# The term eps times sum squared of an attention norm, spread over 64 columns on TensorE instead of on VectorE

**Trace summary.** The page is one execution under the profiler, slowest core; times in us unless marked ns, Lnnn a source line. Parts: engine busy times, 40 slices in busy tenths (PEclk is TensorE's granted clock), DMA queues, the critical chain, the costliest instruction groups (busy, mean ns, idle before and its releaser), DMA issues.

```text
span 1267.4 us, 18007 instructions
## 1 busy us (share of the span) xinstructions
PE 1132.0 (89%) x6629; PEld 855.9 (68%) x6629; DVE 630.1 (50%) x904; ACT 533.1 (42%) x802; POOL 217.8 (17%) x256
## 2 busy tenths in 40 slices
PE   4999999999998999998887999999989988989960
PEld 4999988899996666666665886655655555555530
DVE  7322233334335556655567985554455444445526
ACT  8112132044335444544444765545445544445520
POOL 4000001130300111001123222222222212222210
PEclk8999999999999999999998999999999999999995
DMA  9420004523004333222187899999999999999868
GB/s 262 101 68 1 1 34 151 181 103 118 18 1 126 92 84 84 84 80 72 42 324 291 335 384 385 421 427 399 401 394 379 408 397 405 398 395 386 361 250 358
DMA packets 66249, 291.53 MB, mean 230 GB/s; under 512 B 10696, under 2 KB 36328, under 8 KB 53648
## 3 DMA queue, kind: packets, MB, share of 16 engines
q1 hardware_dynamic: 48176, 243.38, 50.5%
q0 software_dynamic: 16720, 42.65, 9.0%
q10 hardware_dynamic: 1296, 4.72, 0.9%
HBM read 270.62 MB, written 37.92 MB: 243 GB/s over the span
## 4 chain that ended last, share of the span: by engine, by line
PE 60%; DMA 20%; ACT 7%; DVE 6%; issue 6%; SPq 1%; DVEq 0%; ACTq 0%; POOLq 0%
DMA wu<-in_w_up 16%; PE ps L1002 9%; PE ps L1004 9%; PE ps L1003 9%; PE ps L1342 4%; PE ps L1294 4%; PE ps L1296 4%; PE ps L1295 4%; PE ps L1115 3%; PE ps L1083 2%; PE ps L1097 2%; DMA y<-expert_rows 2%; PE ps L1308 2%; PE ps L1283 2%; DVE probs L2026 1%
## 5 line engine op out<-in xcount | busy, mean ns | idle before, releaser
L2078 DVE TENSOR_TENSOR wu_low<-wu,wu_high 128x2048 fp32r<-128x2048 f32 x36 | 81.1, 2286 | 57.3 <-ACT wu_high L1628 57.3
L1308 PE MATMUL ps<-wu,xa 128*64 128x512 f32 x224 | 102.1, 598 | 0.0
L1308 PE MATMUL ps<-wg,xa 128*64 128x512 f32 x224 | 102.1, 598 | 0.0
L1628 ACT ACTIVATE wd_high<-wd 128x2048 fp32r<-128x2048 f32 x36 | 66.8, 1905 | 79.7 <-DMA wd<-in_w_down 77.9
L2078 DVE TENSOR_TENSOR wd_low<-wd,wd_high 128x2048 fp32r<-128x2048 f32 x36 | 81.2, 2287 | 34.7 <-ACT wd_high L1628 34.4
L1628 ACT ACTIVATE wu_high<-wu 128x2048 fp32r<-128x2048 f32 x36 | 66.9, 1907 | 69.8 <-DMA wu<-in_w_up 69.8
L2078 DVE TENSOR_TENSOR wg_low<-wg,wg_high 128x2048 fp32r<-128x2048 f32 x36 | 81.0, 2289 | 20.9 <-ACT wg_high L1628 20.9
L1002 PE MATMUL ps<-uh,w_high 128*128 128x342 f32 (+1 forms) x256 | 87.5, 342 | 3.1 <-DVE ul L1762 3.1
L1004 PE MATMUL ps<-uh,w_low 128*128 128x342 f32 (+1 forms) x256 | 87.3, 341 | 0.0
L1003 PE MATMUL ps<-ul,w_high 128*128 128x342 f32 (+1 forms) x256 | 87.3, 341 | 0.0
L1628 ACT ACTIVATE wg_high<-wg 128x2048 fp32r<-128x2048 f32 x36 | 66.9, 1907 | 25.6 <-DMA wg<-in_w_gate 24.5
(11 more groups left out here) (370 smaller groups left out, 2878.8 us busy)
## 6 DMA issues: line engine op xcount, KB each, us to landing
wg<-in_w_gate SPq DMA_DIRECT2D x32, 2048.0 KB, 17.0
wu<-in_w_up SPq DMA_DIRECT2D x32, 2048.0 KB, 19.1
wd<-in_w_down SPq DMA_DIRECT2D x32, 2048.0 KB, 20.3
u_rows<-u POOLq DMA_DIRECT2D x16, 512.0 KB, 6.3
y<-expert_rows SPq DMA_DIRECT2D x16, 512.0 KB, 12.1
raw_c<-in_w_in SPq DMA_DIRECT2D x5, 1024.0 KB, 5.5
xin<-in_x SPq DMA_DIRECT2D x8, 512.0 KB, 8.3
zx<-in_x POOLq DMA_DIRECT2D x4, 1024.0 KB, 6.7
```

The costliest lines, as they stand in the source:

```text
L1308: last = mm(ps[HALF * n:HALF * (n + 1), 7, :], xa[:, k, :], raw[m][:, 1, k, :], start=(k == 0), stop=(k == KT - 1))
L1628: A(flat_half(wh[m][:, :, :], n), flat_half(raw_kf(m, s), n), ACT.Copy).then_inc(w_high[m], 1)
L2078: return V.tensor_tensor(flat_half(wl[m][:, s, :, :], n), flat_half(raw_kf(m, s), n), flat_half(wh[m][:, :, :], n).bitcast(F32), ALU.subtr ...
```

**Starting point.**

| what | value |
|---|---|
| time, median of three | 1270.09 us (1268.89 to 1271.43) |
| profiled execution | 1268.89 us, span 1267.4 us |
| PE busy over the span | 1132.0 us (89%) |
| DVE busy over the span | 630.1 us (50%) |
| ACT busy over the span | 533.1 us (42%) |
| 385 to 646 us (attention): norm's transposing matmuls, L1128 | 9.8 us busy, 64 records |
| the same stretch: mean square matmuls, L1131 | 8.3 us busy, 16 records |
| the same stretch: products with v, L1115 | 27.2 + 26.9 us busy, 704 records |
| the same stretch: squares of the sums on DVE, L1879 | 5.5 us busy, 8 records |
| 700 to 1260 us (experts) | PE busy 491.38 us, DMA share 0.95 |

**Reference program.**

```python
def rms_norm(x, g):
    xf = x.astype(jnp.float32)
    y = xf * lax.rsqrt(jnp.mean(xf * xf, axis=-1, keepdims=True) + EPS)
    return (y * g.astype(jnp.float32)).astype(x.dtype)
...
        p = jax.nn.softmax(s, axis=-1)
        return jnp.einsum('bhqk,bkhd->bqhd', p.astype(v.dtype), v)
...
    attn = forgetting_attention(q, k, v, log_f)
    attn = rms_norm(attn, attn_out_g.reshape(ATTN_HEADS, HEAD_DIM)).reshape(Bsz, T, ATTN_WIDTH)
...
    h = h + jnp.concatenate([attn, conv], axis=-1) @ w_out
    h = h + hierarchical_moe(rms_norm(h, g_ffn), w_rg, b_rg, w_re, b_re, w_gate, w_up, w_down)
```

**Patch.** The tile of eps times l squared is 8 columns wide instead of 512. A new job N turns it on TensorE into 8 rows of 128, and VectorE copies these out of PSUM. Job M then multiplies four constant selection matrices (8 x 128, ones where a column belongs to a head) with these 8 rows, in place of the four matmuls of the wide tile against the identity. N stands at place "a" of the step in which M stands at "d", and first in the tail, and it takes a turn in the shared banks, so that the banks of the jobs behind it in the tail are exchanged. The selection matrices are made by GpSimd at the start. The product with v takes only the 16 rows of the meta tokens for the first key block, and the zeros in v are no longer written.

```diff
--- before.py
+++ after.py
@@ -104,10 +104,10 @@
     return PAIRS * r + PAIRS + 2
 
 
-PE_EXTRA = {(0, "d"): "M", (1, "c"): "W0", (1, "d"): "W1", (2, "c"): "U0", (2, "d"): "U1",
+PE_EXTRA = {(0, "a"): "N", (0, "d"): "M", (1, "c"): "W0", (1, "d"): "W1", (2, "c"): "U0", (2, "d"): "U1",
             (3, "c"): "L", (3, "d"): "LT", (5, "b"): "G"}
 META_STEP = UNITS - PAIRS - 2
-DVE_EXTRA = {(-1, "d"): "SQ", (0, "a"): "O", (1, "a"): "A", (1, "b"): "AL", (1, "d"): "W0",
+DVE_EXTRA = {(-1, "d"): "SQ", (0, "a"): "O", (0, "b"): "N", (1, "a"): "A", (1, "b"): "AL", (1, "d"): "W0",
              (2, "a"): "W1", (2, "b"): "U2", (2, "d"): "U0", (3, "a"): "U1", (3, "d"): "L", (4, "a"): "LT",
              (4, "d"): "RT", (5, "c"): "G", (6, "c"): "GT"}
 FOLLOWS = {"G": "S"}
@@ -121,9 +121,9 @@
 
 
 R7, R6 = NT - 1, NT - 2
-PE_TAIL = [("M", R7), ("W0", R7), ("G", R6), ("W1", R7), ("FIRST", R6), ("U0", R7), ("U1", R7), ("L", R7),
+PE_TAIL = [("N", R7), ("M", R7), ("W0", R7), ("G", R6), ("W1", R7), ("FIRST", R6), ("U0", R7), ("U1", R7), ("L", R7),
            ("LT", R7), ("G", R7), ("CNT", 0), ("FIRST", R7), ("KIND", 0)]
-DVE_TAIL = [("O", R7), ("LT", R6), ("A", R7), ("AL", R7), ("RT", R6), ("GL", 0), ("W0", R7),
+DVE_TAIL = [("O", R7), ("N", R7), ("LT", R6), ("A", R7), ("AL", R7), ("RT", R6), ("GL", 0), ("W0", R7),
             ("G", R6), ("W1", R7), ("HOT", R6), ("U2", R7), ("FIRST", R6), ("S", R6), ("GT", R6), ("U0", R7), ("U1", R7), ("GL", 1),
             ("L", R7), ("LT", R7), ("RT", R7)]
 ACT_TAIL = [("ASQ", R7), ("ARS", R7), ("AH", R7), ("GH", 0), ("GE", R6), ("URS", R7), ("U0", R7)]
@@ -133,7 +133,7 @@
             ("FIRST", R7): 3, ("KIND", 0): 6}
 
 XJOBS = [job for u in range(UNITS + 2) for place in "abcd" for job in extras_at(PE_EXTRA, u, place)]
-XJOBS.insert(XJOBS.index(("M", META_STEP // PAIRS - 1)), ("MS", NT - 1))
+XJOBS.insert(XJOBS.index(("N", META_STEP // PAIRS - 1)) + 1, ("MS", NT - 1))
 TAIL_FROM = len(XJOBS)
 XJOBS += PE_TAIL + [("PLACE", 0)]
 XTURN = {job: n for n, job in enumerate(XJOBS)}
@@ -231,7 +231,9 @@
         blockones = small("blockones", [P, P])
         iota128 = small("iota128", [P, P])
         ones64 = small("ones64", [P, P], F32R)
-        l2 = small("l2", [P, H, HD])
+        sel = small("sel", [H, CT, P])
+        l2 = small("l2", [P, H])
+        l2T = small("l2T", [H, P])
         wr = small("wr", [P, KT, WC])
         gattnT = small("gattnT", [P, CT])
         gconvT = small("gconvT", [P, CT])
@@ -768,12 +770,16 @@
             nc.gpsimd.affine_select(out=ident[:], in_=ident[:], compare_op=ALU.not_equal, fill=1.0, base=0,
                                     pattern=[[-1, P]], channel_multiplier=1).then_inc(consts, 1)
             for tile_, value in ((maskf, 0.0), (tri, 1.0), (tris, 1.0),
-                                 (ones, 1.0), (one_b, 1.0), (blockones, 0.0),
+                                 (ones, 1.0), (sel, 0.0), (one_b, 1.0), (blockones, 0.0),
                                  (lf, 0.0), (fz, 0.0), (wr, 0.0), (br_b, NEG)):
                 then(nc.gpsimd.memset(tile_[:], value))
             then(nc.gpsimd.affine_select(out=maskf[:], in_=maskf[:], compare_op=ALU.is_ge, fill=NEG, base=0,
                                          pattern=[[-1, P]], channel_multiplier=1))
 
+            then(nc.gpsimd.affine_select(out=sel[:].rearrange("h c (r d) -> h c r d", r=2),
+                                         in_=sel[:].rearrange("h c (r d) -> h c r d", r=2),
+                                         compare_op=ALU.not_equal, fill=1.0, base=0,
+                                         pattern=[[-2, CT], [-1, 2], [0, HD]], channel_multiplier=1))
             then(nc.gpsimd.affine_select(out=tri[:], in_=tri[:], compare_op=ALU.is_ge, fill=0.0, base=0,
                                          pattern=[[1, P]], channel_multiplier=-1))
             then(nc.gpsimd.affine_select(out=tris[:], in_=tris[:], compare_op=ALU.is_gt, fill=0.0, base=0,
@@ -790,7 +796,6 @@
             then(nc.gpsimd.iota(lim[:], pattern=[[P, 7]], base=P, channel_multiplier=0,
                                 allow_small_or_imprecise_dtypes=True))
             then(nc.gpsimd.memset(prev[:, 0, :], 0.0))
-            then(nc.gpsimd.memset(v[:, NT, :], 0.0))
             nc.gpsimd.memset(tab[:], NOWHERE).then_inc(consts, 1)
 
             slow = dict(allow_slow_non_contiguous=True)
@@ -1108,12 +1113,12 @@
                         pe.wait_ge(pt_out[odd], turns_before(u + 1, odd))
                 n = i + 2
                 for j in range(n * part // parts, n * (part + 1) // parts):
-                    t = (j - 1) % (NT + 1)
+                    r, t = (META, NT) if j == 0 else (P, j - 1)
                     for a in range(2):
                         h = 2 * c + a
                         m = a * n + j
-                        last = mm(ps[HD * a:HD * (a + 1), OB, P * c:P * (c + 1)], v[:, t, HD * h:HD * (h + 1)],
-                                  pT[u % 2][:, P * m:P * (m + 1)], start=(j == 0), stop=(j == n - 1))
+                        last = mm(ps[HD * a:HD * (a + 1), OB, P * c:P * (c + 1)], v[0:r, t, HD * h:HD * (h + 1)],
+                                  pT[u % 2][0:r, P * m:P * (m + 1)], start=(j == 0), stop=(j == n - 1))
                 if part == parts - 1:
                     last.then_inc(pv_done, 1)
 
@@ -1122,11 +1127,13 @@
                 if x_before(job):
                     pe.wait_ge(x_used, x_before(job))
                 b0 = x_bank(job)
-                if kind == "M":
+                if kind == "N":
                     pe.wait_ge(l2_ready, i + 1)
+                    last = nc.tensor.transpose(ps[0:H, b0, 0:P], l2[:, :], ident[:, :])
+                elif kind == "M":
+                    wait_x_used(pe, ("N", i))
                     for c in range(CT):
-                        mm(ps[:, b0, P * c:P * (c + 1)], l2[:, 2 * c:2 * c + 2, :].rearrange("p h d -> p (h d)"),
-                           ident[:, :], start=(c == 0), stop=False)
+                        mm(ps[:, b0, P * c:P * (c + 1)], sel[:, c, :], l2T[:, :], start=(c == 0), stop=False)
                     pe.wait_ge(asq_ready, i + 1)
                     last = mm(ps[:, b0, :], blockones[:, :], asq[:, :], start=False, stop=True)
                 elif kind in ("W0", "W1"):
@@ -1874,14 +1881,18 @@
                 if kind == "SQ":
                     dve.wait_ge(probs_ready, 2 * PAIRS * (i + 1))
                     if i:
-                        wait_x_made(dve, ("M", i - 1))
-                    sums_ = bc(rowsum[:, i % 2, :], [P, H, HD])
-                    V.scalar_tensor_tensor(l2[:, :, :], sums_, EPS, sums_, ALU.mult, ALU.mult).then_inc(l2_ready, 1)
+                        wait_x_made(dve, ("N", i - 1))
+                    V.scalar_tensor_tensor(l2[:, :], rowsum[:, i % 2, :], EPS, rowsum[:, i % 2, :], ALU.mult,
+                                           ALU.mult).then_inc(l2_ready, 1)
                 elif kind == "O":
                     dve.wait_ge(pv_done, PAIRS * (i + 1))
                     if i:
                         dve.wait_ge(aT_ready, i)
                     V.tensor_copy(ot[:, :], ps[:, OB, :]).then_inc(o_taken, 1)
+                elif kind == "N":
+                    job = ("N", i)
+                    wait_x_made(dve, job)
+                    V.tensor_copy(l2T[:, :], ps[0:H, x_bank(job), 0:P]).then_inc(x_used, 1)
                 elif kind == "A":
                     dve.wait_ge(rsa_ready, i + 1)
                     if i:
```

**Effect.** New time over old: 1.0051, so slower.

| | before | after |
|---|---|---|
| median | 1269.60 us (20 runs) | 1275.31 us (20 runs) |
| profiled execution's span | 1267.4 us | 1273.7 us |
| PE busy over the span | 1132.0 us | 1142.1 us |
| mean granted clock of the profiled execution | 0.973 | 0.968 |

The ratio is 1.0051, with a 95% interval of 1.0040 to 1.0063: the change costs 5.7 us by the medians, where 2.0 us were forecast. Two of the changed kernel's 55 executions took 1900.79 and 4342.81 us; they are in no figure here, and their cause is open.

What follows compares the result with a forecast made beforehand. The prediction took TensorE to bound the attention stage. Seven blocks at 0.3 us for the added transpose gave 2.1 us, the rest nothing or hidden; put down as +2.0 us, this gave 1272.1 us, range 1268.7 to 1275.5.

Steps and rivals of the forecast that it cites:

- I count no time for rows: Attention blocks' norm matmuls and product with v: fewer contracted rows, same number of columns, so no time change.
- The added transpose: On TensorE between the scores and the probabilities' transposes: 0.3 us a block, 2.1 us over seven blocks.
- TensorE bounds the stage: Attention stage: the chain of waits runs through TensorE's scores, transposes, products with v and norm matmuls; nothing there gets shorter.
- the shorter squares on VectorE: Norm's squares shrink from a 0.68 us operation to a tiny one; VectorE idled 0.58 us behind it, so no gain.
- the new copy: VectorE's added copy, about 0.28 us like the logits' copy, falls into idle time.
- in the last block: The norm's four matmuls wait for two drains, moving the projection about 0.9 us, hidden by VectorE's 1.16 us weight wait.
- The way to the other side: First block's output copy released about 0.5 us sooner, new transposes hidden in gaps: 1268.5 us; faster by over 0.2%: 0.09.

**Why the prediction was wrong.**

**The main cause.** The kernel became 5.7 us slower because matmuls that contract 8 or 16 rows now stand ahead of matmuls of 128 rows, and TensorE stops for 0.14 to 0.19 us at each such step back to 128. The change with all its new jobs, but with every one of these matmuls filled up to 128 rows, took 1270.73 us against 1270.84 us before (ratio 0.9997, 0.9983 to 1.0011). With the norm's matmuls at 8 rows and the rest at 128 it took 1276.69 us (ratio 1.0047, 1.0030 to 1.0064). With nothing but the product with v brought from 128 to 16 rows the old kernel took 1273.22 us (ratio 1.0030, 1.0017 to 1.0043). The two parts add up to more than the whole (5.9 + 2.4 us by the medians), and the first was timed in six runs only. The stops themselves are some 3.7 us of the 5.7; for the rest see the clock below.

**The step that failed** is the prediction's "I count no time for rows": it took a matmul's cost from its columns alone. For one matmul that holds (the 8-row matmuls have a median record of 270 ns, the 128-row ones 275). It doesn't hold for the matmul behind it. The unchanged mean-square matmul, which follows the norm's four, went from 0.88 to 1.07 us in the chain of waits when these had 8 rows, and back to 0.88 when they had 128. A block's products with v run in four units of two halves each; the half that holds the 16-row key block went from 0.81 to 0.95 us, and two such halves of a block lie on the chain. Together that is 0.19 + 2 x 0.14 = 0.47 us a block.

The Trainium skill gives a mechanism that fits: "TensorEngine Tiling (Array Packing)", section Tiling Modes, under Key Properties, says that changing the tiling mode, not just the tile, drains the TensorE. By that rule the price would come with the change of mode and not with the number of rows; the runs agree, with 0.95 us for the half unit at 16 rows and at 64, and 0.19 us in either direction when 8 and 128 rows alternated. No record here names a mode, so that the steps in rows are changes of mode isn't shown.

**The added transpose** was priced at 0.3 us a block, seven times. It costs 0.05: 0.20 us of its own, but it takes over the start-up that the seven transposes of probabilities behind it paid before (they take 0.77 instead of 0.92 us). So the forecast of 7 x 0.3 = 2.1 us, put down as 2.0, had the right sign and more than half of the slowing per block (0.3 forecast, 0.5 measured at full clock) from the wrong term. That is luck: the term that was priced is nearly nothing, and the one put at nothing is nearly all. The measured 1275.31 us lies just inside the stated range, which ended at 1275.5; most of the chance (0.57) had been on a change within 0.2%, and it was 0.51%.

**What was left out: the clock.** The four block lengths that both profiles have at full clock grew by 0.50 to 0.67 us, most by 0.50 to 0.53, and seven of those are some 3.7 us of the 5.7. In the profiled execution behind the first block TensorE ran about 10 us at half clock (granted 0.50, the 1.2 GHz level), against about 3 us before. The mean granted clock over all runs was 0.968 for the changed kernel (53 runs) and 0.970 for the old one (25 runs); as an estimate from the unrounded means, 0.9678 and 0.9697, that is about 5 us more at half clock, worth up to 2.6 us, and the gaps leave about 2. More steps in rows do bring on more such stretches: with 8 and 128 rows alternating in the norm the kernel took 1291.76 us and had a mean clock of 0.960, with the same order at 128 rows 1273.00 us and 0.969, and behind the third block's norm a drop to 0.50 followed the alternation only in the first. That the few steps of the change itself do so isn't shown: with 16 rows in the product with v alone the profiled execution had the full clock (1.00) all through the attention stage, and one profile of each kernel says little, since the half-clock stretches lie in different places (one near 565 us was in the old kernel's profile and not in the new one's).

**What held.** TensorE bounds the stage; the shorter squares on VectorE brought nothing (it idled 1.10 us behind them instead of 0.58); the new copy fell into idle time; and in the last block the norm's matmuls now wait 0.80 us for a drain, put off the mean square by 0.78 us, and this vanished behind the first expert weights, as forecast. Before, the chain of waits ran through their arrival and reached the squares of the next norm 14.00 us behind the last output copy; now it runs through the norm and reaches them at 13.87 us.

**The way to the other side** that the prediction named, a gain from the earlier output copy in the first block, didn't come. The copy does start 0.08 us behind the start of the squares instead of 0.60, but TensorE now waits for the squares instead (1.15 us before the new transpose, where it had waited 1.26 us for the output copy). The 1268.5 us named for this case don't follow from its 0.5 us either, which from 1270.09 give 1269.6.

**What to carry to other kernels.**

Cutting the contracted rows of a few matmuls in a stream of 128-row ones saves nothing and can cost 0.14 to 0.19 us at each step, also when half the rows stay. A step that falls on a place where TensorE stops anyway, as here where the columns of the weights change from 64 to 128, added nothing. Where the operand can be filled up with zeros once, as here outside the loop, keep all neighbours at 128 rows; where it can't, put the matmuls of few rows side by side (next to each other the norm's cost 0.19 us a block, alternating with 128 rows seven times that), and count the steps on the chain, not the matmuls. Before you call a group of matmuls equal in cost, look at the piece behind it.

**What the runs showed of the hardware that was not expected.**

- A step between 128 and fewer rows costs both ways: pairs of records of 128 columns took 0.22 us with equal rows and 0.41 to 0.42 us with 8 and 128 alternating.
- In the product with v the gap stands in the rows of the weight loads as idle time put down to "issue", 0.17 us where no instruction waits. Behind the norm's 8-row loads no such idle time is listed, and only the chain shows the 0.19 us.
- The trace of before has gaps of this kind too. Between 518 and 535 us there are 0.17 us wherever the loads go from a 128x128 tile to a 128x64 tile of v or back, and 0.36 us between the 64-row loads of the scores and the 128-row transposes behind them. There is none where a 64-column tile follows the 40-column tiles of the router. No run here took one of these away, so what they cost isn't known. The loads of v behind the router's:

```profile
521.88 0.79 PEld L1115 LDWEIGHTS ps<-pT_odd,v 128*64 128x64 f32 x12
```

- The clock's cost can be as large as the gaps': alternating rows cost 9.5 us of gaps and another 9 us by the medians, beside a mean granted clock lower by 0.009.
